# A plain fp32 first unit, and x turned raw: where the row scaling and the first projection are done

## The chip, the cores and the metric
The kernel runs as one program on all 8 cores of one Trainium2 chip. Each core computes 128 of the 1024 rows of the output; for these it needs the keys and values of all rows, and queries of 256. Nothing is exchanged between cores while it runs. The metric is device time in microseconds of the slowest core, for one launch.

## What is computed
The reference is a two-layer decoder trunk for one sequence of 1024 rows of width 1024. The part that the change touches is the very beginning: an RMS norm of x, modulated by the conditioning vector c, and the first projection.

```
shift, scale, gate = split(silu(c) @ a_ada_w + a_ada_b, 3)
u = rms_norm(x, a_norm_g) * (1 + scale) + shift          # u: 1024 x 1024
q, k, v, z = split(u @ a_w_in, 4)                         # a_w_in: 1024 x 4096
q, k = rms_norm per sub-head;  o = differential causal attention (8 heads) of q, k, v
o = rms_norm(o) * (1 - lambda_init) * silu(z);  h = x + gate * (o @ a_w_out)
... shared keys and values from h, then sliding-window attention with sinks, gated, h + gate * (o @ b_w_out)
```
Everything is float32. The norm of a row of x is a root per row: x / sqrt(mean(x^2) + eps).

## The kernel before
**Operands.** TensorE contracts over partitions, so x is needed with its width on the partitions ("turned"): `x_in` holds 8 column blocks d of 128 x 1024 rows. The width of the projection is walked in **units**: one head per unit, 8 of them, u = 0 to 7. A unit's weights are 8 chunks k = 8u + c of 128 x 512 (q, k, v and z of a head), and its products go over 8 row tiles i. Tiles 0 and 1 take all 512 columns, tiles 2 to 7 only the middle 256 (keys and values). The chunks pass through a ring of 11 slots.

**Three passes.** Each projection is computed in fp32r, a one-pass form, from operands split into a high and a low part: `three` adds hi x hi, hi x w_lo and lo x w_hi (L507 to L509). So weights are split by ScalarE (`split_high`, L872: `w_hi`) and by VectorE or GpSimd (`split_low`, L355: `w_lo`), and the modulated x by ScalarE (`u_tmp` L1004, `u_hi` L1007) and VectorE (`low_rows`, L349: `u_lo`). Chunks come to four `raw` tiles of 128 x 512, which are loaded again once their chunk is split.

**The x stage** (0 to about 32 us). x comes in 8 row tiles t of 128 x 1024. ScalarE squares a tile and sums its rows (`x_squares`, L964). For a pair of tiles VectorE forms the variance (L1371), ScalarE a first root by Ln and Exp (L969, L971), VectorE a Newton step (L1235 to L1240) and a diagonal matrix of the roots (`x_diag`, L1366). TensorE then turns and scales a tile at once, by eight products of x with the diagonal (L616), into one of two pairs of PSUM banks; VectorE empties the even tiles (L1376) and ScalarE the odd ones (L976) into `x_in`.

**The first unit** (38 to 83 us). For each column block d, VectorE reduces two 128 x 1024 blocks of `a_ada_w` against silu(c) (`modulation`, L1244) and forms the scale (`smod`, L1256). ScalarE applies scale and shift (`u_tmp`) and rounds (`u_hi`), VectorE subtracts (`u_lo`), and TensorE adds block d to 7 row tiles at once, each in a PSUM bank of its own. The eighth tile has no bank left: `project(0, 7)` runs all 8 blocks afterwards, once ScalarE has copied the first banks out.

**Order.** There is no scheduler: each engine's program is written out by hand, each engine works strictly in its order, and semaphores tie them. SP issues all loads in one queue: x, then for each d a chunk and two modulation blocks (four sets ahead), then the 1 MB table of distances, then unit 1. Behind the first unit VectorE computes a few constants (L1399 to L1408), ScalarE an exponential of them (`lamt`, L1011) and then the copies out of PSUM (`copy_out`, L882 to L888); then follow the key and query norms of head 0, the splits of unit 1's later chunks, and TensorE's unit 1, whose first tile is followed by `turn_queries(0)` (L533), the first step of the attention.

## Time and profile before
| | |
|---|---|
| times of three runs | 492.61, 493.33, 525.21 us (median 493.33) |
| the profiled execution | 490.41 us |
| its span, slowest core (core 6) | 488.6 us |
| spans of the eight cores | 481.4 to 488.6 us |
| busy: TensorE, VectorE, ScalarE, GpSimd | 440.0, 338.9, 253.4, 90.8 us |
| DMA | 75.86 MB, mean 155 GB/s |

The profiled execution is 490.41 us; its span, from the first to the last instruction of core 6, is 488.6 us, and about 2 us lie around it. TensorE is busy in nine tenths of the span, with the exception of the first 38 us: there it waits for x, roots and modulation. Busy time of pipelined products overlaps, so the distance from one start to the next is the better measure of a product's cost.

### The profile page before, as it was taken

The numbers are of one execution on the slowest core, as the hardware profiler recorded it, in microseconds if no ns is written. First come the engines' busy times: TensorE is split into PE (matmuls) and PEld (weight loads), VectorE is DVE, ScalarE is ACT, GpSimd is POOL, SyncE is SP. The second block draws the span as 40 slices with busy tenths as digits, with TensorE's granted clock in tenths as the row PEclk, the third lists the DMA queues.
The fourth block names the chain that finished last, engine by engine and source line by source line (L and its number), as shares of the span: only waits on it lengthen the run. The fifth ranks groups of instructions, "written<-read, shape, count | busy, mean of one in ns | idle before, by whom it ended". The sixth has DMA issues, their size and how long they took to land.

```text
span 488.6 us, 7625 instructions; the slowest of 8 cores (481.4 to 488.6 us)
## 1 busy us (share of the span) xinstructions
PE 440.0 (90%) x2742; PEld 377.5 (77%) x2742; DVE 338.9 (69%) x723; ACT 253.4 (52%) x590; POOL 90.8 (19%) x85
## 2 busy tenths in 40 slices
PE   1867768998799999999999999999997699999996
PEld 1856657798579979979988988998995588574772
DVE  1368876589569788798888978978966526333442
ACT  4654566445445647555564564665564534423740
POOL 0000004403402310420330330330231820000110
PEclk9997998999979999999999999999999999999999
DMA  8988826333634445364264265256227517992001
GB/s 193 299 308 289 246 63 195 107 130 107 174 107 130 152 150 174 94 201 138 92 200 144 89 219 165 88 181 178 74 66 204 179 38 220 323 339 107 1 1 44
DMA packets 28198, 75.86 MB, mean 155 GB/s; under 512 B 3072, under 2 KB 3328, under 8 KB 27904
## 3 DMA queue, kind: packets, MB, share of 16 engines
q1 hardware_dynamic: 28160, 75.37, 49.2%
q8 instruction: 22, 0.36, 0.3%
q14 instruction: 16, 0.13, 0.1%
HBM read 74.84 MB, written 0.52 MB: 154 GB/s over the span
## 4 chain that ended last, share of the span: by engine, by line
PE 56%; DVE 19%; ACT 11%; DMA 9%; issue 3%; POOL 1%; SPq 0%; DVEq 0%; ACTq 0%
PE ps L507 9%; PE ps L509 9%; PE ps L508 9%; PE ps L743 8%; DMA raw<-w_all 6%; PE ps L573 5%; DVE w_lo L355 4%; PE ps L564 2%; PE ps L616 2%; ACT u_tmp L1004 2%; DVE u_lo L349 2%; PE ps L556 2%; ACT u_hi L1007 2%; PE ps L557 2%; DVE ada L1244 2%
## 5 line engine op out<-in xcount | busy, mean ns | idle before, releaser
L507 PE MATMUL ps<-w_hi,u_hi 128*128 128x256 f32 (+1 forms) x512 | 165.4, 323 | 20.1 <-DVE u_lo L349 15.5
L508 PE MATMUL ps<-w_lo,u_hi 128*128 128x256 f32 (+1 forms) x512 | 160.6, 314 | 0.0
L509 PE MATMUL ps<-w_hi,u_lo 128*128 128x256 f32 (+1 forms) x512 | 160.5, 314 | 0.0
L507 PEld LDWEIGHTS ps<-w_hi,u_hi 128*128 128x128 f32 x512 | 99.1, 194 | 29.5 <-DVE u_lo L349 10.7
L509 PEld LDWEIGHTS ps<-w_hi,u_lo 128*128 128x128 f32 x512 | 99.0, 193 | 5.6
L508 PEld LDWEIGHTS ps<-w_lo,u_hi 128*128 128x128 f32 x512 | 99.3, 194 | 5.2
L355 POOL TENSOR_TENSOR w_lo<-raw,w_hi 128x512 fp32r<-128x512 f32 x37 | 52.9, 1431 | 159.9 <-ACT w_hi L872 147.9
L1244 DVE CUSTOM_DVE_ANT_0 adabuf<-adabuf,c_silu,prm 128x1024 f32<-128x1024 f32 x52 | 82.0, 1577 | 0.0
L872 ACT ACTIVATE w_hi<-raw 128x512 fp32r<-128x512 f32 x80 | 48.7, 624 | 27.6 <-DMA raw<-w_all 27.4
L922 ACT ACTIVATE e<-e,negm 128x1024 f32<-128x1024 f32 (+1 forms) x32 | 34.8, 1091 | 32.7 <-DVE negm L1314 32.7
L355 DVE TENSOR_TENSOR w_lo<-raw,w_hi 128x512 fp32r<-128x512 f32 x43 | 39.0, 908 | 8.8 <-ACT w_hi L872 8.5
L888 ACT ACTIVATE st<-ps 128x256 f32<-128x256 f32 x64 | 24.4, 387 | 33.7 <-PE ps L509 33.6
L573 PE MATMUL ps<-st,aT 128*128 128x128 f32 x240 | 31.0, 284 | 3.1 <-ACT aT L929 3.1
L573 PEld LDWEIGHTS ps<-st,aT 128*128 128x128 f32 x240 | 29.7, 200 | 3.6 <-ACT aT L929 3.5
L556 PE MATMUL ps<-kk,qst 128*128 128x512 f32 (+1 forms) x64 | 25.8, 403 | 1.8 <-DVE negm L1314 1.0
L1314 DVE CUSTOM_DVE_ANT_0 e<-ps,bias,negm 128x512 f32<-128x512 f32 x32 | 22.7, 748 | 4.1 <-PE ps L557 3.9
L557 PE MATMUL ps<-kk,qst 128*128 128x512 f32 (+1 forms) x64 | 24.3, 380 | 0.0
L616 PE MATMUL ps<-x_diag,x_row 128*128 128x128 f32 x128 | 17.7, 306 | 7.2 <-DVE x_diag L1366 7.2
L1314 DVE CUSTOM_DVE_ANT_0 e<-ps,bias 128x512 f32<-128x512 f32 (+1 forms) x32 | 19.3, 623 | 6.2 <-PE ps L557 4.6
L616 PEld LDWEIGHTS ps<-x_diag,x_row 128*128 128x128 f32 x128 | 17.1, 220 | 8.0 <-DVE x_diag L1366 8.0
L1298 DVE TENSOR_TENSOR kk<-ps,kk 64x512 fp32r<-64x512 f32 x16 | 10.9, 684 | 14.9 <-ACT kk L915 14.9
L1331 DVE SCALAR_TENSOR_TENSOR e<-e,ratio 128x1024 f32<-128x1024 f32 (+1 forms) x16 | 20.6, 1288 | 0.6
(193 smaller groups left out, 665.5 us busy)
## 6 DMA issues: line engine op xcount, KB each, us to landing
adabuf<-ada_w SPq DMA_DIRECT2D x52, 512.0 KB, 3.9
raw<-w_all SPq DMA_DIRECT2D x80, 256.0 KB, 3.3
ada<-ada_w SPq DMA_DIRECT2D x12, 512.0 KB, 11.0
wb_ring<-w_b SPq DMA_DIRECT2D x12, 512.0 KB, 13.1
x_row<-x_rows SPq DMA_DIRECT2D x8, 512.0 KB, 11.2
raw<-w_b SPq DMA_DIRECT2D x4, 512.0 KB, 8.4
wb_u<-w_b SPq DMA_DIRECT2D x4, 512.0 KB, 9.8
wb_late<-w_b SPq DMA_DIRECT2D x4, 512.0 KB, 10.8
```

The costliest lines, as they stand in the source:

```text
L355: eng.tensor_tensor(w_lo[:, w_slot(k), :], raw_chunk(k), w_hi[:, w_slot(k), :].bitcast(F32), ALU.subtract).then_inc(w_low[k % 2], 1)
L507: pe.matmul(o, s_hi, w_hi[:, s, t], start=start, stop=False)
L508: pe.matmul(o, s_hi, w_lo[:, s, t], start=False, stop=False)
L509: return pe.matmul(o, s_lo, w_hi[:, s, t], start=False, stop=stop)
L556: pe.matmul(o, qst[:, 0, 2 * t + s, :], kk[:, s, lo:hi], start=True, stop=False)
L573: mm = pe.matmul(ps[:, B_OUT, t * P:(t + 1) * P], aT[:, j * P:(j + 1) * P], st[:, V0 + NT * (h % 2) + j, :], start=(j == t), stop=(j == NT ...
L616: mm = pe.matmul(ps[:, x_bank(t) + d // 4, (d % 4) * P:(d % 4 + 1) * P], x_row[:, t, d * P:(d + 1) * P], x_diag[:, t, :], start=True, stop ...
L743: mm = pe.matmul(ps[:, bank, :], rows[:, c, :], wb_chunk(n), start=(c == 0), stop=(c == KD - 1))
L872: act.activation(w_hi[:, w_slot(k), :], raw_chunk(k), ACT.Copy).then_inc(w_high[k % 2], 1)
L922: act.activation(e, e, ACT.Exp, scale=-1.0, bias=negm[:, t, s:s + 1], accum_out=lsum[:, t, s:s + 1]).then_inc(exped, 1)
L1244: dve.tensor_tensor_reduce(weights, weights, c_silu[:, :], 1.0, prm[:, C_ADAB + j:C_ADAB + j + 1], ALU.mult, ALU.add, mod[:, j:j + 1]).the ...
L1314: dve.tensor_tensor_reduce(e, ps[:, B_SCORE + s, lo - FW * c:hi - FW * c], bias[:, t, lo:hi], -1.0, negm[:, t, 2 + s:3 + s] if c else HUGE ...
```

## The change
In the x stage TensorE turns raw x by transposes with the identity, as soon as a tile has landed. The roots take another way: once a group of tiles has its diagonals, a product of a 128 x 128 matrix of ones with each diagonal puts the roots of 128 rows along the columns of every partition; ScalarE copies these to SBUF (`root_rows`), and VectorE multiplies them in while it empties the banks, now for all eight tiles. The groups are (0,1), (2,3), (4,5), (6), (7).

The first unit is computed with plain fp32 products, one instruction where there were three, of `x_in` modulated in place and of raw weights that are loaded straight into free slots of the ring (`first_chunk`). All eight tiles are carried at once: tiles 2 to 7 need 256 columns each and share banks 2 to 4 in pairs. A bank shared by two sums is first set to zero by a product with a zero matrix (`zero_bank`). The split of x is still made for units 1 to 7: `u_hi` by ScalarE behind the modulation, `u_lo` over `x_in` by VectorE once TensorE has read that block. The splits of the first eight chunks are dropped, and with them the counts of splits start at chunk 8.

```diff
+X_GROUPS = ((0, 1), (2, 3), (4, 5), (6,), (7,))
...
-        x_copied = [sem("x_copied_dve"), sem("x_copied_act")]
+        x_copied, x_rowed = sem("x_copied"), sem("x_rowed")
...
+        def proj_out(u, i):
+
+            if u == 0 and i > 1:
+                return ps[:, 1 + i // 2, i % 2 * 2 * P:(i % 2 + 1) * 2 * P]
+            return ps[:, i % 2, 0:FW] if i < 2 else ps[:, i % 2, P:3 * P]
...
+        def first_chunk(c):
+
+            return wb_ring[:, 4 + c // 2 + (c % 2) * RING, :]
...
         def x_bank(t):
 
-            return 4 + 2 * (t % 2)
+            return (6, 0)[t % 2]
+
+        def root_rows_out(g):
+            return ps[:, 4 + (g + 1) % 2, 0:P * len(X_GROUPS[g])]
...
         def low_rows(eng, d):
             eng.wait_ge(u_high, d + 1)
-            eng.tensor_tensor(u_lo[:, d, :], u_tmp[:, d % 2, :], u_hi[:, d, :].bitcast(F32), ALU.subtract).then_inc(
-                u_low, 1)
+            eng.wait_ge(*((w_used, d + 1) if d < KD - 1 else (proj, NT)))
+            eng.tensor_tensor(u_lo[:, d, :], x_in[:, d, :], u_hi[:, d, :].bitcast(F32), ALU.subtract).then_inc(u_low, 1)
...
             def load_ada0(d):
                 at_least(sp, smod_done, d - ADA_SLOTS + 1)
+                sp.dma_start(first_chunk(d), w_all[d]).then_inc(ada0_loaded[2 * d % (2 * ADA_SLOTS)], 16)
...
             for d in range(KD):
                 load_ada0(d)
-                load_w(d)
...
+            def zero_bank(bank):
+                pe.matmul(ps[:, bank, :], junk[:, :], flat(c_bc[:, 0:4, :]), start=True, stop=False)
...
+            zero_bank(2)
+            zero_bank(3)
+
+            def roots_to_rows(g):
+                for n, t in enumerate(X_GROUPS[g]):
+                    pe.wait_ge(x_scaled, t + 1)
+                    mm = pe.matmul(root_rows_out(g)[:, n * P:(n + 1) * P], ones[:, :], x_diag[:, t, :], start=True, stop=True)
+                mm.then_inc(x_turned, 1)
+
             for t in range(NT):
-                pe.wait_ge(x_scaled, t + 1)
-                if t > 1:
-                    x_copy_done(pe, t - 2)
+                pe.wait_ge(x_loaded[t], 16)
+                if t == 1:
+                    pe.wait_ge(s_silu, 2)
+                at_least(pe, x_copied, t - 1)
                 for d in range(KD):
-                    mm = pe.matmul(ps[:, x_bank(t) + d // 4, (d % 4) * P:(d % 4 + 1) * P], x_row[:, t, d * P:(d + 1) * P],
-                                   x_diag[:, t, :], start=True, stop=True)
-                mm.then_inc(x_turned, 1)
-
-            x_copy_done(pe, NT - 2)
-            x_copy_done(pe, NT - 1)
+                    pe.transpose(ps[:, x_bank(t) + d // 4, (d % 4) * P:(d % 4 + 1) * P], x_row[:, t, d * P:(d + 1) * P], ident[:, :])
+                for g in range(len(X_GROUPS)):
+                    if X_GROUPS[g][-1] == t:
+                        roots_to_rows(g)
+            pe.wait_ge(x_rowed, 5)
+            zero_bank(4)
+            keep_clock(5, 10)
+
+            pe.wait_ge(x_copied, NT)
             for c in range(KD):
-                pe.wait_ge(u_low, c + 1)
-                for i in range(NT - 1):
-                    project(0, i, (c,))
-            project(0, NT - 1, range(KD))
+                pe.wait_ge(u_mod, c + 1)
+                for i in range(NT):
+
+                    t = slice(0, FW) if i < 2 else slice(P, 3 * P)
+                    mm = pe.matmul(proj_out(0, i), x_in[:, c, i * P:(i + 1) * P], first_chunk(c)[:, t],
+                                   start=(c == 0 and i < 2), stop=(c == KD - 1 and (i < 2 or i % 2 == 1)))
+                    if c == KD - 1:
+                        mm.then_inc(proj, 1)
+                    elif i == NT - 1:
+                        mm.then_inc(w_used, 1)
...
+            def x_root_rows(g):
+                first, last = X_GROUPS[g][0], X_GROUPS[g][-1]
+                act.wait_ge(x_turned, g + 1)
+                act.activation(flat(root_rows[:, first:last + 1, :]), root_rows_out(g), ACT.Copy).then_inc(x_rowed, 1)
...
             x_seeds(0)
             x_squares(2)
+            x_root_rows(0)
             x_squares(3)
             x_seeds(1)
-            x_out(1)
             x_squares(4)
+            x_root_rows(1)
             x_squares(5)
             x_seeds(2)
-            x_out(3)
             x_squares(6)
+            x_root_rows(2)
+            x_seeds(3)
             x_squares(7)
-            x_seeds(3)
-            x_out(5)
-            x_out(7)
-
+            x_root_rows(3)
+            x_seeds(4)
+            x_root_rows(4)
+
+            act.wait_ge(x_copied, NT)
             for d in range(KD):
-                split_high(d)
-                if d == 0:
-                    x_copy_done(act, NT - 2)
-                    x_copy_done(act, NT - 1)
                 act.wait_ge(smod_done, d + 1)
-                at_least(act, u_low, d - 1)
-                act.activation(u_tmp[:, d % 2, :], x_in[:, d, :], ACT.Identity, scale=smod[:, 0, d:d + 1],
+                act.activation(x_in[:, d, :], x_in[:, d, :], ACT.Identity, scale=smod[:, 0, d:d + 1],
                                bias=mod[:, 2 * d:2 * d + 1]).then_inc(u_mod, 1)
                 act.wait_ge(u_mod, d + 1)
-                act.activation(u_hi[:, d, :], u_tmp[:, d % 2, :], ACT.Copy).then_inc(u_high, 1)
+                act.activation(u_hi[:, d, :], x_in[:, d, :], ACT.Copy).then_inc(u_high, 1)
...
             def x_out(t):
-                dve.wait_ge(x_turned, t + 1)
+                dve.wait_ge(x_rowed, min(t // 2, 3) + 1 + (t == NT - 1))
                 out_t, in_t = x_turned_out(t)
-                dve.tensor_copy(out_t, in_t).then_inc(x_copied[0], 1)
...
             for d in range(KD):
+                first_block(2 * d)
                 first_block(2 * d + 1)
                 first_scale(d)
-                split_low(dve, d)
-                if d + 1 < KD:
-                    first_block(2 * d + 2)
-                low_rows(dve, d)
-
+                if d > 1:
+                    low_rows(dve, d - 2)
+            low_rows(dve, KD - 2)
             split_low(dve, 9)
+            low_rows(dve, KD - 1)
```

How the order moves is seen on two engines. **VectorE in the x stage**, from the variance of the second pair: `x_in<-ps` is an emptying, `x_s` the small operations of a root, `x_diag` a diagonal. Before the change, from there to the second emptying:

```order
L1371 TENSOR_SCALAR x_s_56<-x_s_55 128x2 [waits x_squared]
L1376 COPY x_in<-ps 128x8x128 [waits x_turned]
L1235 TENSOR_TENSOR x_s_58<-x_s_57 128x2 [waits x_seed]
L1237 SCALAR_TENSOR_TENSOR x_s_59<-x_s_58,x_s_56 128x2 [waits x_newton]
L1240 SCALAR_TENSOR_TENSOR x_s_60<-x_s_59,x_s_57 128x2 [waits x_newton]
L1366 TENSOR_SCALAR x_diag<-ident,x_s_60 128x128 [waits x_root]
L1366 TENSOR_SCALAR x_diag<-ident,x_s_60 128x128
L1371 TENSOR_SCALAR x_s_56<-x_s_55 128x2 [waits x_squared]
L1376 COPY x_in<-ps 128x8x128 [waits x_turned]
```

With the change, the same place on VectorE, to the third emptying:

```order
L1415 TENSOR_SCALAR x_s_57<-x_s_56 128x2 [waits x_squared]
L1420 TENSOR_TENSOR x_in<-ps,root_rows 128x8x128 [waits x_rowed]
L1279 TENSOR_TENSOR x_s_59<-x_s_58 128x2 [waits x_seed]
L1281 SCALAR_TENSOR_TENSOR x_s_60<-x_s_59,x_s_57 128x2 [waits x_newton]
L1284 SCALAR_TENSOR_TENSOR x_s_61<-x_s_60,x_s_58 128x2 [waits x_newton]
L1410 TENSOR_SCALAR x_diag<-ident,x_s_61 128x128 [waits x_root]
L1410 TENSOR_SCALAR x_diag<-ident,x_s_61 128x128
L1420 TENSOR_TENSOR x_in<-ps,root_rows 128x8x128 [waits x_rowed]
L1415 TENSOR_SCALAR x_s_57<-x_s_56 128x2 [waits x_squared]
L1420 TENSOR_TENSOR x_in<-ps,root_rows 128x8x128 [waits x_rowed]
```

Both emptyings of a pair stand on VectorE, and each waits for the root rows (`x_rowed`) that ScalarE copies.

**ScalarE in the x stage**, from the square of tile 2 to the square of tile 5 (`x_junk<-x_row`), with the change:

```order
L1010 ACTIVATE x_junk_51,x_s_56<-x_row 128x1024 [waits x_squared,x_loaded2]
L1022 ACTIVATE root_rows<-ps 128x256 [waits x_turned]
L1010 ACTIVATE x_junk_52,x_s_56<-x_row 128x1024 [waits x_squared,x_loaded3]
L1015 ACTIVATE x_s_58<-x_s_57 128x2 [waits x_var]
L1017 ACTIVATE x_s_58<-x_s_58 128x2 [waits x_seed]
L1010 ACTIVATE x_junk_51,x_s_56<-x_row 128x1024 [waits x_squared,x_loaded4]
L1022 ACTIVATE root_rows<-ps 128x256 [waits x_turned]
L1010 ACTIVATE x_junk_52,x_s_56<-x_row 128x1024 [waits x_squared,x_loaded5]
```

The copies of root rows stand between the squares, where ScalarE's emptyings (`x_in<-ps`) stood behind them.

**VectorE in the first unit**, one turn (ISA is the modulation with its read-out), before the change:

```order
L355 TENSOR_TENSOR w_lo<-raw,w_hi 128x512 [waits w_high_odd]
L1244 ISA ada_2_66,mod<-ada_2_66,c_silu,prm 128x1024 [waits ada0_loaded4]
L1244 ISA mod 128x1
L349 TENSOR_TENSOR u_lo<-u_tmp,u_hi 128x1024 [waits u_high]
L1244 ISA ada_2_66,mod<-ada_2_66,c_silu,prm 128x1024 [waits ada0_loaded5]
L1244 ISA mod 128x1
L1256 SCALAR_TENSOR_TENSOR smod<-mod,prm 128x1 [waits mod_set]
```

With the change, one turn of VectorE at the same place:

```order
L1288 ISA adabuf,mod<-adabuf,c_silu,prm 128x1024 [waits ada0_loaded6]
L1288 ISA mod 128x1
L1288 ISA adabuf,mod<-adabuf,c_silu,prm 128x1024 [waits ada0_loaded7]
L1288 ISA mod 128x1
L1300 SCALAR_TENSOR_TENSOR smod<-mod,prm 128x1 [waits mod_set]
L369 TENSOR_TENSOR u_lo<-x_in,u_hi 128x1024 [waits w_used,u_high]
```

The split of a weight chunk (`w_lo`) is gone, and `u_lo` stands two turns behind its scale and also waits for TensorE (`w_used`).

## Rows read from the trace of the kernel before
**Rows 1.** The page: its head, the chain by engine, one group (mean ns of one).
```profile
span 488.6 us, 7625 instructions; the slowest of 8 cores (481.4 to 488.6 us)
...
PE 56%; DVE 19%; ACT 11%; DMA 9%; issue 3%; POOL 1%; SPq 0%; DVEq 0%; ACTq 0%
...
L888 ACT ACTIVATE st<-ps 128x256 f32<-128x256 f32 x64 | 24.4, 387 | 33.7 <-PE ps L509 33.6
```
**Rows 2.** Windows: us, busy us by engine (instructions), granted clock, DMA share, GB/s.
```profile
10.00:20.00 10.00, 7.66 (x45) 7.66 (x46) 3.40 (x13) 5.22 (x13) 0.00 (x0) 1.00 1.01 317
...
50.00:60.00 10.00, 6.85 (x44) 5.93 (x44) 8.74 (x15) 5.59 (x7) 0.00 (x0) 1.00 0.88 264
...
38.00:41.70 3.70, 3.59 (x11) 3.05 (x12) 3.08 (x7) 2.39 (x3) 0.00 (x0) 0.50 0.77 234
...
414.00:450.00 36.00, 36.00 (x132) 20.61 (x131) 11.09 (x42) 11.55 (x36) 0.00 (x0) 1.00 0.81 270
```
**Rows 3.** The chain of waits, to 89 us: start, us, what.
```profile
19.75 2.19 ACT x_junk L964 x4
...
31.47 1.27 DVE ada L1244
...
34.26 1.25 ACT u_tmp L1004
35.53 1.07 ACT u_hi L1007
36.62 1.23 DVE u_lo L349
37.85 1.19 DVE ada L1244
39.28 1.25 ACT u_tmp L1004
...
88.39 0.44 PE ps L533 x4
```
**Rows 4.** The timeline, x stage to the unit's first product: start, us, instruction, [idle before].
```profile
4.35 0.69 DVE L1359 COPY c_bc<-csil 128x1024 f32<-128x1024 f32 x1
...
5.19 1.94 PE L608 MATMUL ps<-ident,c_bc 128*128 128x128 f32 x8 [5.19 <-DVE c_bc L1359]
...
11.41 0.16 DVE L1235 TENSOR_TENSOR x_s<-x_s 128x2 f32<-128x2 f32 x1 [0.99 <-ACT x_s L971]
...
12.00 0.48 DVE L1366 TENSOR_SCALAR x_diag<-ident,x_s 128x128 f32<-128x128 f32 x2
...
12.34 10.03 PE L616 MATMUL ps<-x_diag,x_row 128*128 128x128 f32 x64 [5.21 <-DVE x_diag L1366]
...
16.16 1.23 DVE L1376 COPY x_in<-ps 128x1024 f32<-128x1024 f32 x1 [1.33 <-PE ps L616]
...
24.09 3.84 PE L616 MATMUL ps<-x_diag,x_row 128*128 128x128 f32 x32 [1.72 <-DVE x_diag L1366]
...
38.11 0.77 PE L507 MATMUL ps<-w_hi,u_hi 128*128 128x512 f32 x1 [6.03 <-DVE u_lo L349]
```
**Rows 5.** The timeline of TensorE, late: plain fp32 products of 512 columns.
```profile
414.08 3.60 PE L743 MATMUL ps<-raw,ub 128*128 128x512 f32 x8
417.52 3.60 PE L743 MATMUL ps<-wb_u,ub 128*128 128x512 f32 x8
```
**Rows 6.** The timeline behind the first unit, ScalarE, TensorE and VectorE.
```profile
76.49 0.20 ACT L1011 ACTIVATE lamt<-lamt 128x2 f32<-128x2 f32 x1 [3.16 <-DVE lamt L1408]
...
78.30 0.39 PE L507 MATMUL ps<-w_hi,u_hi 128*128 128x256 f32 x1 [1.77 <-ACT st L888]
...
82.78 0.40 PE L507 MATMUL ps<-w_hi,u_hi 128*128 128x512 f32 x1
...
86.22 0.68 DVE L355 TENSOR_TENSOR w_lo<-raw,w_hi 128x512 fp32r<-128x512 f32 x1
...
88.23 0.60 PE L533 MATMUL ps<-ident,qd 128*128 128x128 f32 x4
```

114 lines of the change are left out of this document (66 added, 48 removed).

## The prediction, made before the changed kernel was run
> **What bounds the kernel now.** I read the spans first: all eight cores lie within 7 us of each other, so no core or die is a special case, and core 6 (488.6 us, in an execution of 490.41 us) is the one profiled [rows 1]. The profile's own chain gives TensorE 56% of the span, VectorE 19% and ScalarE 11% [rows 1]; the change touches only what lies before about 88 us, so the shares are read there. Two stages matter. In the **x stage** (to 31.5 us) x is turned tile by tile. In the **first unit** (38.1 to 82.8 us) the chain is a ring that TensorE is not part of: `u_tmp` 1.25, `u_hi` 1.07, `u_lo` 1.23, the second half of the modulation 1.19, then `smod`, and the next `u_tmp` starts 5.02 us after the last [rows 3]. Eight turns of that ring set the pace, and TensorE has about 3.1 us of work in each (it is busy 6.85 of 10 us, [rows 2]). From 82.78 us on TensorE works on unit 1, and its first transposes for the attention start at 88.23 us [rows 6]. That is my **yardstick**: what the later chain gets from the change is how much earlier or later this point comes. Nothing behind it is edited, and the stream of loads and products is the same.
>
> **The x stage, removed and added.** Before, eight products with a diagonal turn and scale a tile, and VectorE and ScalarE share the emptying. Now TensorE transposes raw x, a product with ones puts the roots into rows, ScalarE copies them to SBUF, and VectorE alone empties and multiplies all eight tiles. Prices: two squares with their read-outs 2.19, so 1.1 each [rows 3]; the three small operations of a root 0.59 (11.41 to 12.00) and its two diagonals 0.48, 1.0 us for a pair with its start; an emptying 1.23, of which some 1.15 in a row [rows 4]. No row shows a 128x1024 product of PSUM with a broadcast row. `u_lo`, which reads two tensors of this size, takes 1.23, the copy out of PSUM 1.23: I take that, bounded by 0.69 (the 128x1024 copy within SBUF, [rows 4]) and 1.27 (the modulation's form, [rows 3]). A transpose costs 0.11 (four in 0.44, [rows 3]), a plain product of 128 columns 0.24 (sixteen in 3.84), and both double at TensorE's lower clock: tile 0's eight products ran from 12.34 to 16.16 us, 3.8 us where eight later take 1.9 [rows 4].
>
> First emptying: the transposes of c start at 5.19 as before and end at 6.9; the two zeroing products of 512 columns (0.86 each at the upper clock by [rows 5], 1.72 at the lower) go to 10.3; two tiles of transposes to 13.5; two products with ones to 14.5; ScalarE's copy (0.39, the form of L888 in [rows 1]) to 14.9. The square of tile 3 stands behind that copy in ScalarE's queue, and the variance of pair 1 stands ahead of the first emptying in VectorE's: 14.9 + 1.2 + 0.2 = **16.3 us**, where the old one started at 16.16 [rows 4]. The lighter transposes are used up here by the zeroing and the new round trip.
>
> Next pairs: the emptyings of tiles 0 and 1, with the pair's roots (1.0) between them, end at 19.6. Then a ring closes over three engines: transposes of the next tile and two products (1.4 at the upper clock, 2.6 at the lower), 0.15 to be seen, ScalarE's copy 0.39, its square of tile 5 1.15 with the wait, the variance 0.2, two emptyings 2.3 and the roots 1.0, together 6.6 to 7.8 us: 26.2 to 27.4. The third pair's root rows are there at 28.1 to 30.5. From there VectorE has the emptyings of 4 to 7, two single-tile roots (0.8 each) and short waits for the rows of tile 6: 6.6 to 7.6 us. So the first modulation starts at 34.7 to 38.1; TensorE is lightly used in this stage, which speaks for the lower clock, so I take **36.7** against 31.47 [rows 3]: **5.2 us later**. Of the loads, x is first in SP's queue as before, and the first weights and modulation tiles follow in the same bytes (1.31 MB a step); 317 GB/s [rows 2] puts the first set there by about 24 us, so they cost nothing here. The eight first weights now go to empty ring slots and wait for no split; the 1 MB table and the first raw tiles of unit 1 follow the last modulation tile, asked for some 20 us ahead of use.
>
> **To the first product.** The old way from the first modulation to TensorE was 6.64 us (31.47 to 38.11), since `u_hi`, `u_lo` and `w_lo` had to be ready. Now only the modulated x is needed: 2.79 to the `u_tmp` form, 1.25 for it, 0.1: 4.1 us, at **40.8**. This gives back 2.5.
>
> **The first unit.** It costs TensorE 8 x (2 x 0.86 + 6 x 0.432) = 8 x 4.31 = 34.5 us, by four plain 512-column products in 3.44 us (414.08 to 417.52, [rows 5]) and half of it for 256 columns, where three fp32r passes of 512 take 3 x 0.23. VectorE's turn is two modulations 2.4, `smod` 0.35 and `u_lo` 1.2, 3.95 us, ScalarE's 2.4: both under 4.31, and `u_lo` two steps back waits only for what TensorE has just read. TensorE paces the unit. Ten clock-keeping products end some 2 us ahead of it; before, the unit began at a granted 0.50 for 3.7 us, a loss of 1.8 [rows 2]. I add 0.9, with 0 and 1.9 as ends: it ends at 40.8 + 34.5 + 0.9 = **76.2 us**. The old unit ran 38.11 to 82.78, 44.7 us, its last rows after a wait of 1.77 [rows 6].
>
> **Behind it.** What was ready early is now late. The last `u_lo` waits for the unit's last product; behind it on VectorE stand the small constants whose last result ScalarE's `lamt` exponential needs, and all of ScalarE's copies out of PSUM are queued behind that: 1.25 + 0.95 = 2.2 us, so `lamt` at 78.4 against 76.49. From `lamt` the old rows take 10.4 us to the end of the last `w_lo` of unit 1 (86.90) [rows 6], through copies, squares, roots and splits in the same order. TensorE then needs 0.7 at the upper clock, 11.1 in all. It will have sat idle for about 3 us and worked in pieces; if that costs it the clock, the last three chunks take 1.38 each and the sum is 12.8. I take 12.2: the yardstick moves to **90.6 us, 2.4 later** than 88.23. With the ends of each step it is 34.7 + 4.1 + 34.5 + 2.2 + 11.1 = 86.6 (1.6 earlier) to 38.1 + 4.1 + 36.4 + 2.2 + 12.8 = 93.6 (5.4 later).
>
> **The sum.** 490.4 + 2.4 = 492.8 for the profiled execution. The median of the three runs shown is 493.33, 2.9 above it, so the same difference gives **495.7 us**, and 491.7 to 498.7 for this case alone. A measurement of this kernel can tell about 2%, 9.9 us, from no change.
>
> **Rivals.**
> (1) *The x stage is bound by VectorE's work, not by the ring.* If the waits overlap, 16.3 + 8 x 1.15 + 3.9 for roots and variances puts the first modulation at 29.4, 7.3 earlier than I have it: 488.4 us. For it: in the old stage both emptying engines had slack. Against: squares and emptyings are queued behind one another in the order shown, and each pair of banks is reused only after its emptying. Chance 0.10.
> (2) *Only the first unit counts.* If the x stage and the tail cost nothing extra, 44.7 becomes 34.5: 10.2 us less, 483.1. Against it stand eight emptyings on one engine. Chance 0.03, and this alone is faster by over 2%.
> (3) *Slower: TensorE does not hold its upper clock in the first unit.* Half speed costs half of each microsecond; it decides from 15 of the 34.5 us on (7.5 on top of 2.4 is 2%), and gives 503.2. For it: after a gap of 1.77 us the 24 passes from 78.30 to 82.78 took 4.48 us, where 0.12 each would be 2.9 [rows 6]. Against: with plain fp32 products back to back TensorE is busy 36.00 of 36 us at a granted 1.00 [rows 2], and the new unit is as dense. Chance 0.08. The Trainium skill has a rule that speaks against the change here: TensorE: Matmul & The Clock Gate, Part 1, says that once three cores of a die run dense matmuls a current limit takes the die to 13/16 of its clock. By that rule the unit would take 34.5 x 16/13 = 42.5 us, 8.0 more, an estimate from that page; the granted 1.00 just named disagrees with it in this kernel.
> (4) *The loads pace the unit.* A step asks for 1.31 MB in 4.31 us, 304 GB/s. Saturated stretches moved 317, the old unit 264 [rows 2]. At 264 a step takes 4.96: 0.65 more over four to eight steps, 498.3 to 500.9. Against: the old 264 was set by a 5 us ring, and four sets are loaded ahead. Chance 0.07.
>
> **How the numbers follow.** My forecast has 0.72. The range from 489 to 502 takes it in with (4) and the upper half of what runs scatter around (1), and leaves out (2), (3) and part of (1), under 2 in 10. Faster by over 2%: 0.04, (2) and a little of (1). Slower by over 2%: 0.10, (3) and (4) where it meets the forecast's upper end. Within: 0.86.
>
> **What would show it.** Right: the first emptying near 16, the first modulation at 35 to 38, the first product of the unit near 41, a turn of 4.3 us with TensorE busy throughout and VectorE waiting for TensorE before `u_lo`, `lamt` near 78, and the attention's first transposes near 90. Wrong: a first modulation before 32, turns over 4.6 us (then the granted clock or waits on the loads say which), or a difference that arises behind 95 us.

## The result: within 2%, some 6 us slower

The changed kernel takes **499.19 us** (median of four runs, 496.17 to 499.66) against 493.24 for the kernel before, with one run more than the prediction had: a ratio of 1.0098, 95% interval 1.0065 to 1.0132. (The ratio and its interval take only executions in the fast state, the medians all of them.) The difference is real and lies inside 2%. The forecast was 495.7 with a range from 489 to 502: no difference of 2%, as predicted, but 6 us more and not 2.4.

The profiled execution took 499.04 us. The page of the changed kernel, its head, its chain by engine, and two groups (as in [rows 1]):

```profile
span 497.3 us, 7453 instructions; the slowest of 8 cores (489.0 to 497.3 us)
...
PE 63%; DVE 16%; ACT 8%; DMA 7%; issue 3%; POOL 1%; SPq 0%; DVEq 0%; ACTq 0%
...
L665 PE MATMUL ps<-wb_ring,x_in 128*128 128x256 f32 (+1 forms) x128 | 39.1, 473 | 1.9 <-ACT x_in L1048 1.9
...
L651 PE MATMUL ps<-ident,x_row 128*128 128x128 f32 x64 | 12.2, 357 | 9.7 <-DVE x_in L1420 9.7
```

TensorE's share of the chain went from 56% to 63% and VectorE's from 19% to 16% [rows 1]: in the first unit TensorE is now the pace (L665), as intended. The spans of the eight cores differ by more than the effect that I look for, so I compare **means over the eight cores** of the start of the same event, read from each core's timeline:

| mean of 8 cores, us | before | after | difference |
|---|---|---|---|
| first emptying of x | 15.4 | 14.1 | -1.3 |
| first modulation | 30.4 | 35.2 | +4.8 |
| first product of the first unit | 37.0 | 39.4 | +2.4 |
| `lamt` | 75.4 | 79.3 | +3.9 |
| yardstick (first transposes of the attention) | 87.5 | 92.7 | +5.2 |
| clock-keeping ahead of the second layer | 404.7 | 410.2 | +5.5 |
| end of the span | 485.7 | 493.2 | +7.5 |

Five of the 7.5 us are there at the yardstick, 0.3 is added over the next 300 us, and 2 us come in the last 80. Those are three places to explain: the x stage, the unit with its tail (the way from `lamt` to the yardstick), and a late one.

**The x stage.** The timeline of the changed kernel, core 0, one turn of the ring over three engines (start, us, instruction, [idle before]):

```profile
14.04 1.22 DVE L1420 TENSOR_TENSOR x_in<-ps,root_rows 128x1024 f32<-128x1024 f32 x1
...
16.15 1.22 DVE L1420 TENSOR_TENSOR x_in<-ps,root_rows 128x1024 f32<-128x1024 f32 x1
...
17.52 1.94 PE L651 MATMUL ps<-ident,x_row 128*128 128x128 f32 x8 [1.05 <-DVE x_in L1420]
...
20.34 0.38 ACT L1022 ACTIVATE root_rows<-ps 128x256 f32<-128x256 f32 x1 [4.70 <-PE ps L642]
20.62 1.05 ACT L1010 ACTIVATE x_junk<-x_row 128x1024 f32<-128x1024 f32 x1
...
21.80 0.17 DVE L1415 TENSOR_SCALAR x_s<-x_s 128x2 f32<-128x2 f32 x1 [4.43 <-ACT x_junk L1010]
21.87 1.22 DVE L1420 TENSOR_TENSOR x_in<-ps,root_rows 128x1024 f32<-128x1024 f32 x1
...
28.59 1.23 DVE L1420 TENSOR_TENSOR x_in<-ps,root_rows 128x1024 f32<-128x1024 f32 x1 [3.33 <-ACT root_rows L1022]
...
36.07 1.28 DVE L1288 CUSTOM_DVE_ANT_0 ada<-ada,c_silu,prm 128x1024 f32<-128x1024 f32 x1
```

Emptyings of a pair start at 14.04, 21.87 and 28.59: 7.8 and 6.7 us apart. In between everybody waits in turn: TensorE for a pair of banks, ScalarE for the roots, VectorE for the square that stands behind ScalarE's copy. The emptying with its multiplication takes 1.22 us, as much as the plain copy of before [rows 4]. The waits of the same kernel from 5 to 36 us (total, times, longest):

```profile
ACT root_rows L1022 <- PE ps L642: 14.6, 5, 4.7
...
DVE x_s L1415 <- ACT x_junk L1010: 11.6, 3, 4.7
PE ps L651 <- DVE x_in L1420: 9.7, 5, 2.9
```

**The unit.** Windows of core 0 of the changed kernel (us, busy us by engine, granted clock, DMA share, GB/s, as in [rows 2]):

```profile
42.00:44.00 2.00, 2.00 (x5) 1.23 (x4) 1.93 (x5) 1.70 (x3) 0.00 (x0) 0.50 1.02 328
...
46.00:48.00 2.00, 2.00 (x7) 1.02 (x6) 1.01 (x1) 0.33 (x1) 0.00 (x0) 1.00 0.71 223
48.00:62.00 14.00, 14.00 (x46) 10.00 (x45) 10.44 (x19) 6.01 (x6) 0.00 (x0) 0.81 0.99 331
...
427.00:443.00 16.00, 16.00 (x55) 10.32 (x55) 5.38 (x16) 3.42 (x10) 0.00 (x0) 0.82 0.99 354
```

The same two stretches of core 0 in the kernel before:

```profile
48.00:62.00 14.00, 9.99 (x63) 8.62 (x61) 12.10 (x21) 8.47 (x9) 0.00 (x0) 1.00 0.81 251
427.00:443.00 16.00, 16.00 (x62) 10.35 (x60) 4.59 (x16) 3.85 (x13) 0.00 (x0) 1.00 0.87 296
```

TensorE is busy throughout the new unit, at a granted 0.81 from 48 to 62 us on all eight cores (0.81 to 0.83). On core 0 the clock was full from 46 to 48 us; cores 2 to 5 were at 0.81 or 0.82 there already. Behind 62 us it is 0.99 on core 0, with TensorE as busy as before. In the kernel before it was busy for 9.99 of those 14 us at 1.00. Later it falls a second time, in a stretch that the change did not touch: 427 to 443 us, on all eight cores (0.82 to 0.92). The chain of waits of the changed kernel shows what that costs, in two equal groups of products:

```profile
420.11 6.87 PE ps L787 x16
...
429.03 8.40 PE ps L787 x16
```

6.87/8.40 is 0.82. So 8 us of work at that clock lose 1.5, and the 16 us stretch some 2.9 on core 0. Over the eight cores the stretch stood at 0.87 in the mean, which is worth 2.

**The tail.** The timeline of the changed kernel, core 0, behind the unit, where [rows 6] has the kernel before:

```profile
79.44 1.23 DVE L369 TENSOR_TENSOR u_lo<-x_in,u_hi 128x1024 fp32r<-128x1024 f32 x1 [1.94 <-PE ps L665]
...
81.34 0.20 ACT L1055 ACTIVATE lamt<-lamt 128x2 f32<-128x2 f32 x1 [7.06 <-DVE lamt L1463]
...
82.36 0.80 PE L527 MATMUL ps<-w_hi,u_hi 128*128 128x512 f32 x1 [3.03 <-ACT st L934]
...
88.78 1.72 POOL L374 TENSOR_TENSOR w_lo<-raw,w_hi 128x512 fp32r<-128x512 f32 x1 [0.96 <-ACT w_hi L916]
...
89.29 1.76 DVE L374 TENSOR_TENSOR w_lo<-raw,w_hi 128x512 fp32r<-128x512 f32 x1
...
91.11 0.50 PE L527 MATMUL ps<-w_hi,u_hi 128*128 128x512 f32 x1 [2.63 <-DVE w_lo L374]
...
93.49 0.79 PE L527 MATMUL ps<-w_hi,u_hi 128*128 128x512 f32 x1 [0.41 <-DVE w_lo L374]
...
94.93 0.99 PE L555 MATMUL ps<-ident,qd 128*128 128x128 f32 x4
```

`lamt` waits for the last `u_lo` and the constants behind it, 2.0 us behind the unit's end. From `lamt` to the yardstick it is now 13.6 us here (13.5 in the mean), where the kernel before needs 12.1 in the mean. The rows show two causes. A split `w_lo` that takes 0.68 us alone [rows 6] takes 1.76 when it begins while GpSimd's is under way. All eight cores of the changed kernel have one such split in the tail. In the kernel before, cores 2 and 7 have one there too, and they need 13.0 us from `lamt` to the yardstick where the six others need 11.7 to 11.8; core 2's:

```profile
82.33 1.77 DVE L355 TENSOR_TENSOR w_lo<-raw,w_hi 128x512 fp32r<-128x512 f32 x1
```

The other cause is smaller: the three passes from 93.49 us on take 1.44 us, where 0.7 is their price at the upper clock; the granted clock from 91 to 95 us is 0.67.

### The profile page after: what moved, and what is told of

Read it like the earlier page. It is cut to its first block, busy times and chain, and to the rows that moved or that the text cites. A ratio compares the mean times of both kernels' runs of the same rounds, so it can differ in the third digit from the quotient of the medians.

```text
span 497.3 us, 7453 instructions; the slowest of 8 cores (489.0 to 497.3 us)
## 1 busy us (share of the span) xinstructions
PE 456.0 (92%) x2656; PEld 377.7 (76%) x2656; DVE 339.2 (68%) x723; ACT 246.4 (50%) x585; POOL 91.8 (18%) x87
## 4 chain that ended last, share of the span: by engine, by line
PE 63%; DVE 16%; ACT 8%; DMA 7%; issue 3%; POOL 1%; SPq 0%; DVEq 0%; ACTq 0%
PE ps L787 8%; PE ps L527 8%; PE ps L528 8%; PE ps L529 8%; PE ps L665 8%; DMA raw<-w_all 6%; PE ps L595 5%; DVE w_lo L374 4%; PE ps L586 2%; PE ps L578 2%; PE ps L579 2%; ACT w_hi L916 2%; PE ps L651 2%; PE ps L792 2%; PE ps L859 1%
## 5 line engine op out<-in xcount | busy, mean ns | idle before, releaser
L527 PE MATMUL ps<-w_hi,u_hi 128*128 128x256 f32 (+1 forms) x448 | 145.1, 324 | 9.8 <-DVE w_lo L374 4.7
L529 PE MATMUL ps<-w_hi,u_lo 128*128 128x256 f32 (+1 forms) x448 | 141.1, 315 | 0.0
L528 PE MATMUL ps<-w_lo,u_hi 128*128 128x256 f32 (+1 forms) x448 | 140.9, 314 | 0.0
L527 PEld LDWEIGHTS ps<-w_hi,u_hi 128*128 128x128 f32 x448 | 86.8, 194 | 18.6 <-DVE w_lo L374 7.5
L529 PEld LDWEIGHTS ps<-w_hi,u_lo 128*128 128x128 f32 x448 | 86.4, 193 | 5.2
L528 PEld LDWEIGHTS ps<-w_lo,u_hi 128*128 128x128 f32 x448 | 86.7, 194 | 4.6
L934 ACT ACTIVATE st<-ps 128x256 f32<-128x256 f32 x64 | 24.4, 387 | 33.6 <-PE ps L529 33.5
L665 PE MATMUL ps<-wb_ring,x_in 128*128 128x256 f32 (+1 forms) x128 | 39.1, 473 | 1.9 <-ACT x_in L1048 1.9
L374 DVE TENSOR_TENSOR w_lo<-raw,w_hi 128x512 fp32r<-128x512 f32 x35 | 32.6, 930 | 8.1 <-ACT w_hi L916 7.8
L665 PEld LDWEIGHTS ps<-wb_ring,x_in 128*128 128x128 f32 x128 | 26.6, 208 | 14.2 <-issue 11.0
L651 PE MATMUL ps<-ident,x_row 128*128 128x128 f32 x64 | 12.2, 357 | 9.7 <-DVE x_in L1420 9.7
## 6 DMA issues: line engine op xcount, KB each, us to landing
ada<-ada_w SPq DMA_DIRECT2D x12, 512.0 KB, 12.2
```

What stands on the lines that cost most here:

```text
L374: eng.tensor_tensor(w_lo[:, w_slot(k), :], raw_chunk(k), w_hi[:, w_slot(k), :].bitcast(F32), ALU.subtract).then_inc(w_low[k % 2], 1)
L527: pe.matmul(o, s_hi, w_hi[:, s, t], start=start, stop=False)
L528: pe.matmul(o, s_hi, w_lo[:, s, t], start=False, stop=False)
L529: return pe.matmul(o, s_lo, w_hi[:, s, t], start=False, stop=stop)
L665: mm = pe.matmul(proj_out(0, i), x_in[:, c, i * P:(i + 1) * P], first_chunk(c)[:, t], start=(c == 0 and i < 2), stop=(c == KD - 1 and (i < ...
```

## The experiments

My theory: the x stage costs 5 us by its ring; the unit is TensorE's work plus what the granted clock takes, since TensorE now works without a pause on real data; the rest is the tail. The rivals: the x stage is bound by VectorE's work; the loads pace the unit; the changed order alone, not the clock, makes the unit long.

The kernels ran on three chips (6, 1 and 14). Which chip gave the result above is not known; I call it the first. On the three a granted 0.81 also comes to the kernel before, and wherever a profile of these chips caught it, it lasted some 160 us. A pair of cores (2k and 2k+1) in an execution counts as **fallen** when its mean granted clock is under 0.945; kept ones lie above 0.96. Of the kernel before 34 of 84 pairs fell, which puts its median near 507 us. By this measure no pair of the changed kernel fell on the first chip (0.952 to 0.973), since its two stretches at 0.81 are short. Medians therefore mix two things, so I give them beside the kernel before on the same chip, and read the theories from the stages (means over the eight cores) and from cores that kept their clock.

| kernel | first modulation | first product | `lamt` | yardstick | median | before, same chip |
|---|---|---|---|---|---|---|
| before | 30.4 | 37.0 | 75.4 | 87.5 | | |
| changed | 35.2 | 39.4 | 79.3 | 92.7 | | |
| new_x_stage | 35.3 | 41.8 | 80.3 | 92.1 | 513.6 | 509.4 |
| new_unit | 28.8 | 33.0 | 74.1 | 87.6 | 500.5 | 509.4 |
| zero_weights | 35.3 | 39.4 | 76.6 | 90.1 | 500.0 | 509.4 |
| constants_ahead | 35.0 | 39.2 | 77.6 | 91.5 | 504.2 | 509.4 |
| changed_again | 34.8 | 39.0 | 82.2 | 95.8 | 505.5 | 507.0 |
| three_banks | 26.6 | 30.8 | 74.1 | 87.7 | 499.6 | 507.0 |
| three_banks_constants | 27.2 | 31.3 | 69.2 | 82.6 | 496.8 | 507.0 |
| three_banks_old_unit | 27.1 | 33.5 | 72.1 | 84.1 | 506.7 | 507.0 |
| best_again | 26.7 | 30.8 | 66.4 | 80.1 | 495.9 | 506.1 |
| best_zero_weights | 26.8 | 31.0 | 65.3 | 78.6 | 499.6 | 506.1 |

**new_x_stage**: the new x stage alone, with the three passes of before.

```diff
-                pe.wait_ge(u_mod, c + 1)
-                for i in range(NT):
...
+                pe.wait_ge(u_low, c + 1)
+                for i in range(NT - 1):
+                    project(0, i, (c,))
+            project(0, NT - 1, range(KD))
```

> The kernel before with the new x stage alone (raw transposes, root rows, all eight emptyings on VectorE); the first unit stays split in three passes. Theory: the ring over TensorE, ScalarE and VectorE makes the x stage 4.8 us longer in the mean of the cores (first modulation near 35.2 us where it was 30.4), and nothing gives that back: about 4 to 5 us slower than before, 497 to 498 us, at a granted clock of 1.00 through the first unit and late in the kernel. Rival: the x stage is no cost by itself, the loss is all in the first unit: then this kernel is within 1 us of before.

The first modulation comes at 35.3, 4.9 later than before, and the product another 6.5 behind it. Its waits are the changed kernel's, from 5 to 36 us:

```profile
ACT root_rows L997 <- PE ps L625: 13.2, 5, 4.7
DVE x_s L1393 <- ACT x_junk L985: 11.1, 3, 5.3
```

The x stage alone costs 4.9 us to its end, whichever unit follows. Nothing gives it back: cores that kept their clock took 491.3 us on average, those of the kernel before on that chip 486.1.

**new_unit**: the plain unit alone, with the diagonals and the shared emptying of before.

```diff
-                    pe.transpose(ps[:, x_bank(t) + d // 4, (d % 4) * P:(d % 4 + 1) * P], x_row[:, t, d * P:(d + 1) * P], ident[:, :])
+                    mm = pe.matmul(ps[:, x_bank(t) + d // 4, (d % 4) * P:(d % 4 + 1) * P], x_row[:, t, d * P:(d + 1) * P],
+                                   x_diag[:, t, :], start=True, stop=True)
```

> The changed kernel with the old x stage: TensorE turns and scales by products with the diagonals, VectorE and ScalarE share the emptying; the first unit is plain fp32 as changed. Theory: first modulation near 30.4, first product of the unit near 34.5, and then all of the changed kernel's course moved up by some 4.8 us: about 494 us, within 2 us of before, so that the plain first unit by itself gives nothing. The granted clock still falls to 0.81 for some 15 us in the unit, and again late. Rival: the first unit alone is a gain of 5 us or more (488 or less), and the two halves of the change spoil each other.

First product at 33.0 and yardstick at 87.6, the same as before although the unit starts 4.0 earlier: from first product to `lamt` it takes 41.1 us, and 19 of 20 pairs fell. Cores 0 and 1 of the profiled execution are the pair that kept its clock. Their unit took 34.7 us with real weights, where the six others took 39.9 to 40.9; their yardstick came at 84.4 and 82.3, and they ended at 485.1 and 479.2, 482.1 on average against 486.1 for cores of the kernel before that kept theirs. So at the full clock this kernel is some 4 us ahead, on this one pair, and the fall takes it. (Of the 4.0 us by which the unit starts earlier, 1.5 are there at the first modulation already; what moved that was not tried.) The fall comes with the plain unit more often than with the x stage (10 of 20 with the new x stage alone, 11 of 28 for the kernel before on that chip).

**zero_weights**: the changed kernel with the first unit's products taken against a tile of zeros. It leaves out the queries, keys and values of head 0.

```diff
+            pool.memset(wb_ring[:, RING + 3, :], 0.0)
...
-                    mm = pe.matmul(proj_out(0, i), x_in[:, c, i * P:(i + 1) * P], first_chunk(c)[:, t],
+                    mm = pe.matmul(proj_out(0, i), x_in[:, c, i * P:(i + 1) * P], wb_ring[:, RING + 3, t],
```

> The changed kernel, where the products of the first unit take a tile of zeros instead of head 0's weights (head 0's part of the result is left out); every instruction, load and wait is the same. Theory: the granted 0.81 between 48 and 62 us comes from what these dense plain fp32 products do on all cores at once, and zeros take that away: granted 1.00 there once the start is over, the unit 2.5 to 3 us shorter (near 36.5 us from first to last product instead of 39.1). If the second stretch of 0.81, near 430 us, is set off by the first, it goes too and the kernel is 4 to 5 us faster than the changed one (494); if it stands by itself, 2.5 to 3 us (496). Rival: the 0.81 has nothing to do with the data, and the time is that of the changed kernel, 499.

Windows and group of this kernel's profiled core:

```profile
48.00:62.00 14.00, 14.00 (x52) 9.62 (x51) 12.46 (x20) 8.39 (x8) 0.00 (x0) 1.00 1.02 327
427.00:443.00 16.00, 16.00 (x57) 10.27 (x56) 5.51 (x19) 2.51 (x8) 0.00 (x0) 1.00 1.01 363
...
L666 PE MATMUL ps<-wb_ring,x_in 128*128 128x256 f32 (+1 forms) x128 | 34.7, 433 | 2.1 <-ACT x_in L1049 2.1
```

The same instructions, the same loads (327 GB/s, so they do not pace the unit), TensorE just as busy, and from 48 to 62 us the clock stays at 1.00 on all eight cores. The unit takes 34.7 us on six of them, what my sum had before its allowance for the clock, and 36.4 on cores 0 and 1, which began it at the lower clock. So neither the loads nor the changed order makes the unit long. `lamt` comes 2.7 us earlier than in the changed kernel. The later stretch keeps its clock too: at the clock-keeping ahead of the second layer the mean is 405.4, 0.7 above before, and at the end of the spans it is 486.4, still 0.7 above. (The yardstick was 2.6 behind; which part of the 1.9 us between comes from the zeros of head 0 and which from the chip stays open.) Only 2 of 16 pairs fell. The two executions without a fall took 491.5 and 492.0 us, the one of the kernel before on that chip 491.8. This suggests that at the full clock the whole change, gains and costs together, comes to about nothing.

**constants_ahead**: VectorE computes the small constants ahead of the last `u_lo`, so that `lamt` and ScalarE's copies do not wait for it.

```diff
-            low_rows(dve, KD - 1)
-
             dve.wait_ge(s_rows, 16)
...
             last.then_inc(s_lam, 1)
+            low_rows(dve, KD - 1)
             dve.wait_ge(s_lam, 2)
```

> The changed kernel, where VectorE computes the small constants (the inputs of the lamt exponential) ahead of its last u_lo instead of behind it. Theory: ScalarE's copies then start when TensorE ends the unit and not 2.0 us later; TensorE's wait ahead of unit 1 falls from 3.0 to about 1 us, and the first transposes for the attention come 1.5 to 2.5 us earlier: 497 us. Rival: the splits of unit 1's late chunks, not the copies, set that point by themselves (their weights or GpSimd are late): less than 0.5 us.

From first product to the yardstick 52.3 us instead of 53.3, though 14 of 16 pairs fell and the 0.81 lasted longer than in the changed kernel's profile. Against changed_again (below, on another chip), with all cores at 0.81 like here, it is 52.3 instead of 56.8. So the wait for the last `u_lo` was on the path, and the first comparison understates it.

**changed_again**: the changed kernel unaltered, for comparison with the next three on their chip.

> The changed kernel itself, beside the kernel before and the three below on one chip. Theory: its dense plain fp32 unit brings most pairs of cores to a granted 0.81 in every execution, from some 40 us on, where in the kernel before fewer than half of the pairs fall and in some executions none. So nearly all its executions lie close together, with most cores' mean granted clock under 0.97, while those of before spread from 492 to over 505. Rival: the share of pairs that fall is that of before, and the earlier difference was chance.

505.5 against 507.0. All 16 pairs fell, and in the profiled execution the 0.81 stays from some 45 us to 207: from the first product to `lamt` it is then 43.2 us instead of 39.9. The unit itself takes 39.9 to 42.5.

**three_banks**: x gets a third pair of banks (2 and 3, zeroed behind the x stage instead of ahead of it), and squares and root rows change places so that a square no longer waits behind a copy (VectorE's last variances and emptyings likewise). The ten clock-keeping products ahead of the unit become six.

```diff
-            return (6, 0)[t % 2]
+            return (6, 0, 2)[t % 3]
...
-                at_least(pe, x_copied, t - 1)
+                at_least(pe, x_copied, t - 2)
...
             x_squares(2)
-            x_root_rows(0)
             x_squares(3)
+            x_root_rows(0)
```

> The changed kernel with the ring of its x stage cut: three pairs of banks for the turned tiles instead of two (the zeroing of banks 2 and 3 goes behind the stage), a tile's square ahead of the copy of root rows on ScalarE, and the single tiles' variances and roots earlier on VectorE. Theory: the stage was held by a ring over TensorE, ScalarE and VectorE, not by VectorE's work: first modulation near 28 us instead of 35.2 in the mean of the cores, the first transposes for the attention some 6 to 7 us earlier, near 86, where granted clocks are alike. Rival: VectorE's eight emptyings and roots fill the stage, and the first modulation comes less than 2 us earlier.

The emptyings of this kernel on its profiled core, and two of the waits to 30 us:

```profile
14.37 1.23 DVE L1420 TENSOR_TENSOR x_in<-ps,root_rows 128x1024 f32<-128x1024 f32 x1 [0.78 <-ACT root_rows L1022]
...
16.49 1.22 DVE L1420 TENSOR_TENSOR x_in<-ps,root_rows 128x1024 f32<-128x1024 f32 x1
...
18.41 1.22 DVE L1420 TENSOR_TENSOR x_in<-ps,root_rows 128x1024 f32<-128x1024 f32 x1 [0.64 <-ACT root_rows L1022]
...
24.47 3.48 DVE L1420 TENSOR_TENSOR x_in<-ps,root_rows 128x1024 f32<-128x1024 f32 x3
27.86 1.28 DVE L1288 CUSTOM_DVE_ANT_0 ada<-ada,c_silu,prm 128x1024 f32<-128x1024 f32 x1
...
ACT root_rows L1022 <- PE ps L639: 4.9, 5, 1.7
...
PE ps L648 <- DVE x_in L1420: 1.5, 2, 0.9
```

The ring is gone: VectorE goes from its first emptying at 14.37 to the first modulation at 27.86 with hardly a wait, and the mean is 26.6, 8.2 earlier than the changed kernel on this chip. The same work on the same engine takes 13.0 us in the mean from first emptying to first modulation, where the changed kernel needs 20.8 on this chip; VectorE's work was not what bound it. Banks and order were changed together, so their shares are not known. Of these 8.2 us the yardstick got 8.1.

**three_banks_constants**: both edits together.

> The same, with the constants ahead of the last u_lo as well. Theory: both gains add: first modulation near 28, lamt 1.5 us nearer to the unit's end, first transposes for the attention near 84.5 where granted clocks are alike, 7 to 9 us faster than the changed kernel in the same state and 2 to 4 us faster than before in executions where no core falls to 0.81. Rival: unit 1 becomes bound by loads or by GpSimd's splits, and the second gain is under 0.5 us.

496.8, against 507.0 before and 505.5 changed on this chip; the yardstick comes at 82.6, though all 16 pairs fell. Cores 4 and 5 of the profiled execution fell only from some 136 us on, and their unit took 36.4 us. On the six others, at 0.81 in the unit in both profiles, first product to yardstick is 4.7 us shorter than in three_banks, again more than the 2.0 by which `lamt` had trailed the unit.

**three_banks_old_unit**: the quicker x stage with the three passes of before.

> The same three-bank x stage in front of the old first unit with its splits and three passes. Theory: first modulation near 28, then the old ring of 5.0 us a turn, first product near 35, first transposes for the attention near 85: as good as the plain unit, 2 to 4 us faster than before, and the granted 0.81 is as seldom as in the kernel before, because the plain products are gone. Rival: the raw x stage brings the cores to 0.81 as often as the plain unit does.

The yardstick comes 3.4 earlier than before, but the median is 506.7: 9 of 16 pairs fell, about as often as before. Cores that kept the clock took 483.2 on average, those of the kernel before 484.8.

**best_again** (three_banks_constants once more, on chip 14) and **best_zero_weights** (the same, with the zeros of zero_weights; head 0's queries, keys and values are left out).

> The kernel with three pairs of banks for x and the constants ahead of the last u_lo, once more beside new runs of the kernel before, since the first comparison of the two was on a chip where long stretches at a granted 0.81 came and went. Theory (the plain unit's work sets off the 0.81, and the first half is about 5 us shorter): the yardstick's mean near 82.6 us (81 to 84), the granted clock 0.81 in most pairs of cores from some 45 us on, and a time 1 to 3% under that of the kernel before if the kernel before also falls in most executions, within 1% of it if it does not. Rival (the gain of the first comparison came from the kernel before having been caught low there): a ratio to the kernel before of 1.00 or more, whatever the kernel before does.

> The same kernel with the first unit's products taken against a tile of zeros (head 0's queries, keys and values are left out). It gives the time of this course of work where the unit does not set off the fall. Theory (the fall comes from the data that the dense plain products carry): granted clock 1.00 through the unit, first product to lamt 35 to 36 us instead of 37.9, yardstick's mean 79.5 to 80.5, spans of the cores that do not fall near 476 to 479 us, so some 7 us under the kernel before at its undisturbed 484 to 486. Rival (work and its density alone set off the fall, not the data): 0.81 in most pairs and spans near 490 as with real weights.

Here cores with and without the fall stood side by side in one execution. best_again, core 0 and then core 3 (from its windows), core 3's group of the unit, and its `lamt`, now ahead of the last `u_lo`:

```profile
35.00:62.00 27.00, 27.00 (x89) 18.77 (x88) 18.97 (x30) 11.84 (x11) 0.00 (x0) 0.85 0.78 256
...
35.00:62.00 27.00, 27.00 (x102) 19.27 (x102) 20.33 (x32) 14.61 (x14) 0.22 (x1) 1.00 0.79 255
...
L665 PE MATMUL ps<-wb_ring,x_in 128*128 128x256 f32 (+1 forms) x128 | 36.4, 448 | 2.1 <-ACT x_in L1048 2.1
...
66.62 0.20 ACT L1055 ACTIVATE lamt<-lamt 128x2 f32<-128x2 f32 x1 [3.89 <-DVE lamt L1461]
...
67.90 1.23 DVE L369 TENSOR_TENSOR u_lo<-x_in,u_hi 128x1024 fp32r<-128x1024 f32 x1 [1.31 <-PE ps L665]
```

Without the fall the unit takes 36.4 us on core 3 with real weights. That is 1.7 over the 34.7 of the zeros, and its window from 31.4 to 40 us at a mean of 0.80 (part of it at 1.2 GHz, the rest at 2.4) is worth the same 1.7. Cores 2 and 7, which began at the full clock, took 34.7 with real weights. Core 0, at 0.81 for the rest of its unit, took 42.2. `lamt` comes at 66.62, ahead of `u_lo`, so ScalarE copies the first tiles out of PSUM from 66.73 on, while TensorE still works on the last ones: unit end to yardstick is 12.2 us on this core and 12.4 in the mean of the six that kept their clock. The changed kernel and new_unit need 15.5 in the mean (15.3 and 15.8 on the two cores of new_unit that kept it). That is what the constants hold up: some 3 us at the full clock, and 4.4 at 0.81 (11.2 in constants_ahead, 15.6 in changed_again). Cores 2 to 7 end at 472.9 to 479.3; cores 0 and 1 fell and end at 487.0 and 483.0. The yardstick, 80.1 in the mean, is earlier than expected because most cores kept their clock. Over all executions, cores that kept the clock took 475.0 on average against 485.4 for the kernel before on that chip, cores that fell 489.9 against 499.4. The slowest core of an execution decides, and the median is 495.9 against 506.1; the fastest executions are 488.9 and 490.6. So by the medians of all executions this version is 2.0% below the kernel before on both chips that it ran on, and 1.7% below the changed kernel on chip 1. That it is faster for the slowest core where no core falls is **not shown**: none of its eight executions was without a fall, and the kernel before took 490.6 twice on chip 14 without one.

best_zero_weights did not do what I expected. The unit kept its clock, but core 4 fell later:

```profile
35.00:62.00 27.00, 27.00 (x102) 19.13 (x101) 20.43 (x33) 15.35 (x15) 1.90 (x2) 1.00 0.80 258
100.00:150.00 50.00, 45.69 (x290) 41.39 (x289) 39.27 (x79) 25.22 (x62) 12.69 (x9) 0.88 0.40 127
```

14 of 24 pairs fell, with a median of 499.6 where I expected some 480. In the profiled execution only cores 4 and 5 fell, behind 100 us. So with zeros the fall stays out of the unit, but the later units, in three passes of real numbers, can still meet it, as in the kernel before.

When the fall comes matters as well. In the profiled executions it starts between some 35 and 50 us in the kernels with the plain unit and real weights (except cores 4 and 5 of three_banks_constants), and between 136 and 150 us in the others (except cores 0 and 1 of new_x_stage). That profile of new_x_stage has both: cores 0 and 1, at 0.81 from some 49 to 209 us, ended at 497.3 and 501.4; cores 6 and 7, at 0.81 from some 149 to 311, ended at 505.2 and 510.5; the others ended at 486.8 to 494.3. An early fall was the cheaper one there, so part of what the medians give the plain unit may be that it brings the fall early; no run separates this.

## Why the prediction came out as it did

- **First emptying, 16.3: missed**, 14.0 on core 0, 1.3 earlier than before in the mean. The zeroing products ended at 10.04, as priced, but sixteen transposes then took 2.0 us, not 3.2: after 3.4 us of zeroing products the clock was at its upper level (granted 1.00 from 9.8 to 11.8 us). I had kept the lower one for them, and by my own 0.22 each it would have been 3.5.
- **First modulation, 36.7 (+5.2): held**, 36.07 on core 0 and +4.8 in the mean, partly by luck, through errors that cancel: the stage began 1.4 us earlier against the kernel before than priced (2.3 by the clock on core 0), and the ring's first turn (7.8) and its end (7.5) were at the slow end of my 6.6 to 7.8 and 6.6 to 7.6; the second turn (6.7) was not. That the ring is the cause is shown: a third pair of banks and another order gave back 8.2 us.
- **First product, 4.1 behind: held**, 4.17.
- **The unit, 34.5 + 0.9: mis-sized.** The work is right (34.7 with zeros, turns of 4.3), and VectorE waits for TensorE before every `u_lo`, as said. The allowance for the clock is the term that failed: 39.1 us on core 0, so 4.6 for the clock instead of 0.9. By the windows, 14 us at 0.81 lose 2.7, 2 us at 0.50 lose 1.0 and the pieces around it 0.7. In the mean of the cores the unit took 37.9, some 2.5 us over the forecast's 35.4.
- **Rival (3) was the one to weigh more.** It was right in kind, a lower clock in the first unit, and wrong in level: I priced half speed. Its argument against, a granted 1.00 with plain products back to back late in the old kernel [rows 2], was no evidence: that stretch kept its clock in the kernel before and lost it in the changed one, with no edit there. The Trainium skill, TensorE: Matmul & The Clock Gate, Part 1, which I had set aside by that row, says that a current limit holds the whole die at 13/16 of the clock once three of its cores run dense matmuls, while the load lasts, and that all-zero operands do not trip it. The traces agree on the level (0.81) and on the zeros in the unit. They disagree on the die, since in best_again cores 0 and 1 fell while 2 and 3 did not, and on the duration, which was some 14 of the unit's 39 us on the first chip with TensorE just as busy behind it; there the measurement decides. Where the fall lasted to the unit's end, in changed_again, the unit took 39.9 to 42.5, close to the 42.5 that rival (3) works out by that rule. That the first chip's fall was short is luck for the forecast: in changed_again the yardstick comes at 95.8 in the mean, beyond my upper end of 93.6, and the median is beyond my 502.
- **`lamt` 2.2 behind the unit: held**, 2.0. But I looked at the old position of `lamt` only: the same wait also keeps back copies that could start before the unit ends, some 3 us in all at the full clock (best_again).
- **The tail, 12.2: mis-sized**, 13.5 in the mean (13.6 on core 0), outside my bounds (11.1 to 12.8). I had carried over the splits at core 6's old times; here a split of VectorE and one of GpSimd met on every core, 1.08 us more. Cores 2 and 7 of the kernel before already showed it, 13.0 us where core 6 has 11.7. The lower clock on the last passes came as well, which my upper bound had.
- **Nothing behind the yardstick: missed by 2 us.** The difference hardly moves to 405 us (+5.5) and grows to +7.5 by the second fall. In zero_weights, where no core fell at 427 us, it did not grow behind 405 us. Why a change in the first 90 us brings a fall at 427 on that chip was not settled.
- **Rival (1), VectorE's work as the bound: rightly thought unlikely** for this kernel, and its time could be had: it adds up 13.1 us from first emptying to first modulation, and three_banks took 13.0 (26.6 where the rival has 29.4, since it also starts earlier). **Rival (4), loads: wrong**, 327 GB/s with the unit at its full pace. **Rival (2): wrong**, both costs were there.

In the profiled executions the mean of the spans moved by 7.5 us against the 2.4 of the forecast: 2.5 more in the unit, 0.9 in the tail and 2.2 late, less 0.3 ahead of the unit and 0.2 at `lamt`. (The medians moved by 5.9, since the changed kernel's other executions scatter below the profiled one.) What sets off the fall in one pair and not in its neighbour stays open. The runs show that the plain unit with real weights makes it far more frequent, 91 of 100 pairs on the three chips, against 53 of 120 in kernels with the split unit; with zeros it was 2 of 16 and 14 of 24. Pairs of one execution are not independent trials, so these shares are rough.

## What to carry to other kernels

When an edit makes TensorE denser on all cores, price its work also at a granted 0.81 and do not take one stretch at the full clock of the old trace as proof that it will not come; a control with zero operands shows the work alone. When a stage moves to fewer engines, write out the ring of buffers and queue positions before adding up work: here a third pair of banks and a few places in the queues were worth 8 us, more than the whole change had cost. Small results behind a wait that has just become late belong ahead of it: here that was worth another 3 us or more.

## What the runs showed of the hardware

- A granted 0.81 comes to both cores of a pair (0 and 1, 2 and 3, ...) together, with neighbours on the same die at 1.00. Its length differed: about 15 us on the first chip, about 160 us in the profiled executions of the others (43 to 207 us in changed_again, 136 to 298 in best_zero_weights, 149 to 311 in new_x_stage).
- TensorE busy for 14.00 of 14 us: 0.81 with real weights and 1.00 with zeros on all cores. On chip 14 it was 1.00 with real weights on six of eight cores. The unit of 64 plain fp32 products took 34.7 us at the full clock with either operand, and 39.9 to 42.6 where 0.81 lasted to its end.
- A VectorE product of a PSUM tile with a broadcast row, 128x1024, took 1.22 us, like the copy. A VectorE split of 128x512 took 0.68 us alone and 1.76 when it began while GpSimd's was under way.
